# Layer-norm sums in fours, reordered fill work, and a context norm in pieces

**Trace summary.** The page is one execution under the profiler, slowest core; times in us unless marked ns, Lnnn a source line. Parts: engine busy times, 40 slices in busy tenths (PEclk is TensorE's granted clock), DMA queues, the critical chain, the costliest instruction groups (busy, mean ns, idle before and its releaser), DMA issues.

```text
span 3255.8 us, 39686 instructions
## 1 busy us (share of the span) xinstructions
PE 3064.0 (94%) x13201; PEld 2185.2 (67%) x13201; DVE 2132.0 (65%) x4320; ACT 950.2 (29%) x2504; POOL 1220.1 (37%) x1136
## 2 busy tenths in 40 slices
PE   9999999999999999999999999978989999987777
PEld 7698888887887888887885845534435855542224
DVE  7876789755555457765446596667565587577544
ACT  2320012211001002221003464335455465343333
POOL 1003545344434443443430154434443144444332
PEclk9999999999999999999999999999999999999999
DMA  9787989798998997788997899999999899999998
GB/s 363 255 287 280 371 345 351 259 349 308 352 350 342 359 349 255 264 333 311 365 339 261 331 420 420 421 419 404 417 421 391 313 416 420 421 421 422 421 421 358
DMA packets 252469, 1164.47 MB, mean 358 GB/s; under 512 B 27304, under 2 KB 34952, under 8 KB 186400
## 3 DMA queue, kind: packets, MB, share of 16 engines
q0 software_dynamic: 153792, 828.44, 63.1%
q1 hardware_dynamic: 98480, 334.10, 28.3%
q10 hardware_dynamic: 48, 0.05, 0.0%
HBM read 1161.39 MB, written 1.10 MB: 357 GB/s over the span
## 4 chain that ended last, share of the span: by engine, by line
PE 55%; DMA 14%; DVE 6%; ACT 4%; issue 2%; POOL 0%; SPq 0%; ACTq 0%; POOLq 0%; DVEq 0%
PE ps_a L1470 14%; PE ps_b L1533 14%; DMA ring<-in_peer_uv,idx 10%; PE ps_a L1541 7%; PE ps_b L786 5%; PE ps_a L773 3%; DMA arena<-in_peer_uv,idx 3%; ACT arena L1769 2%; DVE ring L2965 2%; PE ps_b L1291 1%; PE ps_b L1236 1%; PE ps_a L1291 1%; ACT L1769 1%; PE ps_b L795 1%; PE ps_b L1027 1%
## 5 line engine op out<-in xcount | busy, mean ns | idle before, releaser
L1470 PE MATMUL ps_a<-ring,arena 128*128 128x512 f32 x1728 | 818.7, 608 | 127.9 <-ACT arena L1769 127.0
L748 POOL DMA_INDIRECT ring<-in_peer_uv,idx x448 | 490.9, 1096 | 885.1 <-PE ps_a L1470 622.5
L2965 DVE SCALAR_TENSOR_TENSOR ring<-ring,h_tm 128x1024 f32<-128x1024 f32 x448 | 546.6, 1223 | 376.8 <-DMA ring<-in_peer_uv,idx 376.1
L711 POOL DMA_INDIRECT ring<-in_peer_uv,idx_now x512 | 577.2, 1127 | 410.0 <-DVE arena L2783 145.5
L1470 PEld LDWEIGHTS ps_a<-ring,arena 128*128 128x128 f32 x1728 | 308.5, 191 | 558.5 <-ACT arena L1769 284.4
L1533 PE MATMUL ps_b<-x_t,ring 128*128 128x256 f32 x2816 | 623.4, 380 | 1.3 <-ACT x_t L1769 0.8
L1533 PEld LDWEIGHTS ps_b<-x_t,ring 128*128 128x128 f32 x2816 | 532.7, 190 | 80.6 <-issue 3.5
L1769 ACT ACTIVATE arena<-ps_b 128x256 f32<-128x256 f32 (+3 forms) x218 | 99.1, 457 | 1207.7 <-PE ps_b L1533 788.3
L1541 PE MATMUL ps_a<-arena,ring 128*128 128x256 f32 x1408 | 318.7, 379 | 0.0
L2783 DVE SCALAR_TENSOR_TENSOR arena<-ring,h_tm 128x1024 f32<-128x1024 f32 x256 | 299.2, 1220 | 19.1 <-DMA ring<-in_peer_uv,idx_now 16.2
L1541 PEld LDWEIGHTS ps_a<-arena,ring 128*128 128x128 f32 x1408 | 267.2, 190 | 39.6 <-issue 3.5
(11 more groups left out here) (462 smaller groups left out, 3367.4 us busy)
## 6 DMA issues: line engine op xcount, KB each, us to landing
ring<-in_ffn SPq DMA_DIRECT2D x264, 512.0 KB
wring<-in_second_w SPq DMA_DIRECT2D x166, 512.0 KB
wring<-in_mix_w SPq DMA_DIRECT2D x120, 512.0 KB
ring<-in_ada_rows POOLq DMA_DIRECT2D x44, 512.0 KB, 6.7
ring<-in_second_w SPq DMA_DIRECT2D x12, 1024.0 KB
ring<-in_peer_uv,idx_now POOLq DMA_INDIRECT x512
ring<-in_peer_uv,idx POOLq DMA_INDIRECT x448
arena<-in_second_w SPq DMA_DIRECT2D x13, 512.0 KB
```

The source lines that it names most:

```text
L711: G.indirect_dma_start(rows[:, s, :], None, table, bass.IndirectOffsetOnAxis(ap=idx_now[:, half, s:s + 1], axis=0)).then_inc(rows_in[s], p ...
L748: G.indirect_dma_start(pairs[slot].rearrange("p c d -> p (c d)"), None, a["peer_uv"], bass.IndirectOffsetOnAxis(ap=idx[:, b, s:s + 1], axi ...
L1470: ins = mm(ps_a[:, b * D + j * 512:b * D + (j + 1) * 512], diags[:, at % DIAGS, :], pairs[at % PAIRS][:, 1, j * 512:(j + 1) * 512], start= ...
L2965: V.scalar_tensor_tensor(row, row, 1.0, h_tm[:, n // SLOTS, :], ALU.mult, ALU.mult, accum_out=dots[:, n % SLOTS:n % SLOTS + 1]).then_inc(d ...
```

**Timings so far.**

| | before |
|---|---|
| time, median (lowest to highest) | 3247.92 us (3243.96 to 3250.51) |
| profiled execution: its time, its span | 3257.73 us, 3255.8 us |
| TensorE matmul busy | 3064.0 us (94%) |
| VectorE busy | 2132.0 us (65%) |
| ScalarE busy | 950.2 us (29%) |
| GpSimd busy | 1220.1 us (37%) |
| chain that ended last: TensorE, DMA, VectorE, ScalarE | 55%, 14%, 6%, 4% |
| mean read from memory over the span | 357 GB/s |

**Reference program.**

```
def layer_norm(x, g, b):
    mu  = mean(x, -1)
    var = mean(square(x - mu), -1)
    return (x - mu) * rsqrt(var + 1e-5) * g + b

# first block, each layer
h = layer_norm(ALPHA * h + 0.5 * swiglu(h, ffn1...), ...)
h = layer_norm(ALPHA * h + mix, ...)                 # convolution, recurrence, pooling, then w_out
h = layer_norm(ALPHA * h + cross_attn(h, mem, ...), ...)
h = layer_norm(ALPHA * h + 0.5 * swiglu(h, ffn2...), ...)

# second block: the context of layer 1
hc = modulate(rms_norm(xc, norm1_gain[1]), csh1, csc1)
kc, vc = keys and values of hc
# each layer's second half: for each token 128 chosen expert rows u and v out of 16384
x = x + g2 * sum_k gate_k * gelu(u_k . h) * v_k
```

**Change tried.**

- The means of a norm come from two sums of four tiles: VectorE adds pairs and then the pairs (`quad`), and TensorE does two products for a mean instead of four. Where the residual follows an `acc_groups`, the first of the two products for the mean is put before the last group (`first_mean`).
- Of the 16 filler products, the first part shrinks from four to one (for modulation rows: from one group to none), and the second part is up to the eighth.
- The scaling by the reciprocal deviation starts with two single tiles, then three pairs.
- The products of zeros before the feed-forwards go; the first down products of a feed-forward start their banks instead. The loop over feed-forward tiles is rolled by one tile, in the same order of products.
- The context norm of the second block's second layer begins at slot 4 of the second 128 instead of 8, and its scaling and modulation are cut into four pieces of two tiles, one a slot; the key and value products move earlier too.

```
@@ -116,8 +116,8 @@
 PART_OUT, PART_BACK = TURNED + 1, TURNED + 3
 EARLY_PARTS = 1
 GATED_AT = {1: 0, 2: 1, 3: 1}
-CTX_RMS, CTX_MEAN, CTX_STD, CTX_NORM, CTX_MOD = (SLOTS + s for s in (8, 11, 14, 17, 19))
-CTX_K, CTX_V = (SLOTS + 22, SLOTS + 25), (SLOTS + 31, SLOTS + 35)
+CTX_RMS, CTX_MEAN, CTX_STD, CTX_NORM, CTX_MOD = (SLOTS + s for s in (4, 6, 8, 9, 11))
+CTX_K, CTX_V = (SLOTS + 15, SLOTS + 20), (SLOTS + 26, SLOTS + 32)
 CTX_TAKE, CTX_STATS, CTX_DEV, CTX_KEYS = (SLOTS + s for s in (38, 41, 44, 47))
 X_RMS, X_MEAN, X_STD, X_NORM, X_MOD = (SLOTS + s for s in (24, 27, 30, 39, 41))
 X_KEYS, X_VALUES = (SLOTS + 44, SLOTS + 46), (SLOTS + 48, SLOTS + 50)
...
@@ -140,6 +140,7 @@
 assert sum(MIX_SUMS) + FF_SLOTS == SLOTS
 
 
+SCALED = (0, 1), (1, 2), (2, 4), (4, 6), (6, 8)
 N_EARLY = 2 * P
 CONSTS = dict(ident=128, mean_d=128, rot=128, cos=256, sin=256, iota=16, rcount=512, restart=256)
 FIRST = dict(ln_g=32, ln_b=32, conv_w=6, lb=4, omlb=4, norm_g=4, pool_scale=2, pool_w=256)
...
@@ -1515,11 +1516,6 @@
             eng.wait_ge(x_masks_in, 32)
             eng.wait_ge(constants_set, 2)
 
-            def clear_sums():
-                for j in range(4):
-                    mm(ps_a[:, j * 512:(j + 1) * 512], zeros[:, 0:P], zeros[:, :], start=True, stop=False,
-                       skip_group_check=True)
-
             def feed_forward(h_ready):
 
                 def gate_up(ft, first=False):
...
@@ -1534,30 +1530,29 @@
                                      x_t[:, k, :], start=k == 0, stop=k == KT - 1)
                         ins.then_inc(ff_done[part], pe.adds(ff_done[part]))
 
-                def down(ft, last=False):
+                def down(ft, last=False, opens=False):
                     eng.wait_ge(hidden_done, pe.next(hidden_done))
                     eng.wait_ge(ff_in[2][ft % 2], pe.next(ff_in[2][ft % 2], 16))
                     for j in range(KT):
                         ins = mm(acc_t[:, j, :], fw[:, ft % 2, 2, j * P:(j + 1) * P], hidden[:, ft % 2, :],
-                                 start=False, stop=last, skip_group_check=True)
+                                 start=opens and j % 2 == 0, stop=last, skip_group_check=True)
                         if j == KT - 1:
                             ins.then_inc(down_done, pe.adds(down_done))
                         elif last and j % 2:
                             ins.then_inc(acc_done, pe.adds(acc_done))
 
                 gate_up(0, True)
+                mod_row_free()
+                gate_up(1)
                 if h_ready == h_have:
                     eng.wait_ge(sc_taken, pe.next(sc_taken))
-                    clear_sums()
-                mod_row_free()
+                down(0, opens=True)
                 per = {f"{n}_in_{s}": 16 * FT_STEP // 2 for n in ("gate", "up", "down") for s in range(2)}
                 with pe.loop(FT_TURNS, hidden_done=FT_STEP, gate_done=FT_STEP, up_done=FT_STEP, down_done=FT_STEP,
                              **per):
-                    for q in range(FT_STEP):
+                    for q in range(1, FT_STEP + 1):
                         gate_up(q + 1)
                         down(q)
-                gate_up(FT - 1)
-                down(FT - 2)
                 pe.skip(chunk_done, WR)
                 for arrived in weights_in:
                     pe.skip(arrived, 16)
...
@@ -1567,24 +1562,27 @@
                 pe.skip(mod_row_taken, 1)
                 down(FT - 1, True)
 
-            def mean_of_pairs(bank, ready):
-                for j in range(4):
+            def mean_of_quads(bank, ready, q0=0):
+                for q in range(q0, 2):
                     eng.wait_ge(ready, pe.next(ready))
-                    ins = mm(bank, mean_d, sq[:, 2 * j, :], start=j == 0, stop=j == 3)
+                    ins = mm(bank, mean_d, sq[:, 4 * q, :], start=q == 0, stop=q == 1)
                 return ins
 
-            def layer_norm(between, feeds=False, inside=None):
-                between(0, 4)
-                mean_of_pairs(ps_c[:, 0:T], resid_pairs).then_inc(mean_done, pe.adds(mean_done))
-                between(4, 8 if between == mod_row_between else 11)
-                if feeds:
-                    clear_sums()
+            def first_mean(j):
+                if j == KT - 1:
+                    eng.wait_ge(resid_quads, pe.next(resid_quads))
+                    mm(ps_c[:, 0:T], mean_d, sq[:, 0, :], start=True, stop=False)
+
+            def layer_norm(between, inside=None, summed=0):
+                between(0, 1)
+                mean_of_quads(ps_c[:, 0:T], resid_quads, summed).then_inc(mean_done, pe.adds(mean_done))
+                between(1, 8)
                 if between != mod_row_between:
                     mod_row_free()
                 if inside:
                     inside()
-                mean_of_pairs(ps_d[:, 0:T], square_pairs).then_inc(var_done, pe.adds(var_done))
-                between(8 if between == mod_row_between else 11, 16)
+                mean_of_quads(ps_d[:, 0:T], square_quads).then_inc(var_done, pe.adds(var_done))
+                between(8, 16)
 
             def mod_row_between(i0, i1):
                 if i0 == 0:
...
@@ -1688,9 +1686,9 @@
                     if k == 2:
                         eng.wait_ge(rec_done, pe.next(rec_done))
 
-                acc_groups(mix, ready=rec_ready, first=(0, 1, 6, 7, 2, 3, 4, 5))
+                acc_groups(mix, ready=rec_ready, first=(0, 1, 6, 7, 2, 3, 4, 5), inside=first_mean)
                 eng.wait_ge(z_done, pe.now(z_done, 0))
-                layer_norm(key_between)
+                layer_norm(key_between, summed=1)
                 for g in range(20, 24):
                     group(g, 2 * g + 2, x_t, h_take if g == 20 else None)
                 eng.wait_ge(z_done, pe.now(z_done, 0))
...
@@ -1737,10 +1735,10 @@
                 eng.wait_ge(z_done, pe.now(z_done, 0))
                 ca_outputs(0)
                 ca_outputs(1)
-                acc_groups(ca_o, ready=co_ready)
-                layer_norm(mod_row_between, True)
+                acc_groups(ca_o, ready=co_ready, inside=first_mean)
+                layer_norm(mod_row_between, summed=1)
                 feed_forward(h_take)
-                layer_norm(mod_row_between, l + 1 < L, finish if l == L - 1 else None)
+                layer_norm(mod_row_between, finish if l == L - 1 else None)
             pe.skip(h_done, KT)
 
 
...
@@ -1781,8 +1779,8 @@
                 eng.wait_ge(ms2_done, ac.next(ms2_done))
                 act(std[:, cols], ps_c[:, cols], ACT.Sqrt, bias=eps[:, 1:2]).then_inc(std2_done, ac.adds(std2_done))
 
-            def modulate(l, part, who, cols=ALL, first=None):
-                for k in range(KT):
+            def modulate(l, part, who, cols=ALL, first=None, tiles=range(KT)):
+                for k in tiles:
                     if k % 2 == 0:
                         eng.wait_ge(norm2_done, ac.next(norm2_done))
                     if first and k == KT // 2:
...
@@ -2163,8 +2161,8 @@
                         squares(ctx_t)
                     elif n == CTX_STD:
                         deviation()
-                    elif n == CTX_MOD:
-                        modulate(1, 0, 1)
+                    elif 0 <= n - CTX_MOD < 4:
+                        modulate(1, 0, 1, tiles=(2 * (n - CTX_MOD), 2 * (n - CTX_MOD) + 1))
                     elif n == CTX_TAKE:
                         qk_take(1, 4, True)
                         values_take(0, True)
...
@@ -2288,7 +2286,7 @@
                 eng.wait_ge(var_done, ac.next(var_done))
                 act(std[:, :], ps_d[:, 0:T], ACT.Sqrt, bias=eps[:, 0:1]).then_inc(std_done, ac.adds(std_done))
                 for k in range(KT):
-                    if k % 2 == 0:
+                    if any(k == k0 for k0, k1 in SCALED):
                         eng.wait_ge(scaled_done, ac.next(scaled_done))
                     act(x_t[:, k, :], r[:, k, :], ACT.Identity, scale=vec(cur, fc, "ln_g", n * KT + k),
                                          bias=vec(cur, fc, "ln_b", n * KT + k)).then_inc(h_done, ac.adds(h_done))
...
@@ -2446,12 +2444,16 @@
                     eng.wait_ge(ada_used, ve.now(ada_used))
                     tiles_done[0] += 1
 
-            def rms(src, cols=ALL):
-                n = cols.stop - cols.start
+            def rms_root(cols=ALL):
                 eng.wait_ge(std2_done, ve.next(std2_done))
                 V.reciprocal(std[:, cols], std[:, cols]).then_inc(dve_step, ve.adds(dve_step))
-                eng.wait_ge(dve_step, ve.now(dve_step))
-                for j in range(4):
+
+            def rms(src, cols=ALL, pairs_of=range(4)):
+                n = cols.stop - cols.start
+                if pairs_of[0] == 0 and len(pairs_of) > 1:
+                    rms_root(cols)
+                eng.wait_ge(dve_step, ve.now(dve_step))
+                for j in pairs_of:
                     V.tensor_tensor(h2[:, 2 * j:2 * j + 2, cols], src[:, 2 * j:2 * j + 2, cols],
```

(36 more changed lines are left out.)

**After the run.** Run time stayed within half a per cent, up by 0.32%.

The changed kernel takes 3258.52 us (median of 11, 3252.27 to 3262.74); the kernel before takes 3247.92 us (median of 11, 3243.96 to 3250.51). The ratio is 1.0032, 95% interval 1.0023 to 1.0041: 10.6 us slower, where 6 us faster was forecast.

The account below looks back on a forecast made before the run. The prediction took one serial chain through the whole program as the bound. Norms at 5 us plus the context norm at 2 us made 7 us, perhaps 1 us swallowed by late weights: 3242 us expected, range 3235 to 3250.

Parts of the forecast that it names:

- the mixer norms' term: First layer's mixer norm, fed by VectorE: nearly nothing gained; the second layer's was not mentioned.
- a slower outcome: Earlier context norm collides with second block's first slots, quads lengthen every variance: some 4 us, 3252 us; slower 0.13.
- The credited gains: Whole program: 5 us in the norms and 2 us from the context norm, 7 us before perhaps 1 us swallowed.
- The gains in the norms: Layer norms on the serial chain: 5 us in all, from cross-attention and feed-forward norms, nearly nothing from the first mixer norm.
- Each cross-attention norm: Both layers' cross-attention norms: about 1.3 us gained in each.
- an earlier mean: Cross-attention norm: with quad sums and no filler in front, the mean comes some 1.4 us sooner.
- a later variance: Cross-attention norm: two added sums of about 0.35 us, not quite repaid by two products fewer; 0.3 us lost.
- a first scaling of one tile: Cross-attention norm's scaling: starting with one tile instead of two (0.70 us) gives back 0.27 us.
- The four feed-forward norms: Feed-forward norms, where VectorE is already behind: 0.7 us gained in each.
- The context norm: Scaling (VectorE 2.50 us) and modulation (ScalarE 4.34 us), spread over slots, should fit between dots: 2 us credited.
- The zero products: They run while TensorE waits for squares, so removing them gives nothing there.
- The late feed-forward weights: Weights arriving after 1009 us, with 9.86 us of waiting, swallow perhaps 1 us of the gain.

**Why the prediction was wrong.**

**The main cause.** The change put the first mean product of a norm ahead of the last of the eight product groups that feed it. In the two mixer norms VectorE reaches the norm late, because its weighted sums wait for gathered rows. TensorE did not start the last group ahead of the waiting product: it stood 3.84 and 4.04 us in front of a group that needed nothing from VectorE. The groups ran afterwards at a mean granted clock of 0.57 and 0.60 and took 6.11 and 5.77 us (one that kept the full clock took 3.62 us), and VectorE, needing them, stood 6.62 and 6.28 us in turn. The wait and the slower group add up to 6.33 and 6.19 us; the two stages were 6.29 and 5.60 us longer than in an execution of the kernel before of typical length. With the product put back behind the group in the mixer norms alone, and all else left changed, the kernel took 3247.89 us, 1.000 times the time before (0.999 to 1.0009). With nothing but this order put into the kernel before, it took 3257.58 us, 1.003 times (1.002 to 1.004). The whole change took 3258.52 us, 10.6 us more than before, 1.0032 times. Both directions give the cause.

**The step that failed.** The prediction put the mixer norms' term at nothing: "nearly nothing" for the first layer's, because VectorE feeds it, and no word on the second layer's. For a slower outcome it thought of the variance and of collisions in the second block, 4 us in all. It had the fact that mattered, that VectorE is what this norm waits for, and did not ask what a wait on VectorE does to the products that stand behind it in TensorE's queue. That term measured some 6 us lost in each layer. The same order costs nothing where VectorE is early: in the second layer's cross-attention norm the early product took 0.43 us and waited for nothing.

The credited gains failed as well. With the product put back, the kernel lies within some 3 us of the time before, not 6 us below it.

**The gains in the norms, 5 us, were mis-sized.** Each cross-attention norm was credited with 1.3 us: 1.4 for an earlier mean, less 0.3 for a later variance, plus 0.27 for a first scaling of one tile. In the first layer the subtraction started 2.09 us after the last residual instead of 3.04: 0.95 us sooner, since the last mean product and its hand-over, put at 0.5 us, took 0.97 us. From there to the reciprocal it took 6.63 us instead of 5.41: 1.22 us lost. The first scaling gave 0.27 us, as expected. The sum is zero.

The run with the mixer norms' product put back parts the 1.22 us. In both its cross-attention norms TensorE stood 2.00 us for the last quad sum, because the filler that used to run there had been moved behind the mean. In the second layer the granted clock stayed at 1.00 behind that wait, and the way from the subtraction to the reciprocal took 6.04 us: 0.63 us lost to the two more sums. The prediction's own terms there, 0.35 us added twice and half of 2.01 us saved, would even have given a gain of 0.3 us. Measured, the last sum on VectorE came 0.92 us later (4.74 us after the start of the subtraction instead of 3.82), and the way from it through the variance products to the root on ScalarE was only 0.30 us shorter (0.79 instead of 1.09). In the first layer the clock was at 0.70 behind the same wait, the two modulation rows that now stand in front of the variance products took 5.14 us instead of 3.60, and the way took 6.64 us, 0.60 us more. At full clock such a norm gained 0.7 us.

The four feed-forward norms were credited with 0.7 us each. In the one at the end of the first layer the mean came 0.99 us sooner, the variance 0.63 us later, the scaling gave 0.27 us, and the residuals took 0.46 us longer, since the quad sum stands between them: 0.2 us gained. In the other three the same count gives nothing.

**The context norm.** Two microseconds were credited for cutting it into pieces. The pieces do run between the dots, and from the 128th slot to slot 246, where the second block's sums turn, three profiles with the norm in one piece have 304.36, 306.66 and 305.93 us, two with it spread 302.64 and 302.70: some 3 us less there. But the whole layer's slots, up to the first slot of the next, take 745.43, 747.04 and 747.43 us against 745.43 and 746.83, and from the first block's last norm to the end it is 1520.73, 1520.38 and 1523.05 us against 1520.08 and 1523.09. So no gain clear of the spread between executions is left at the end. That would fit a stage paced by expert rows (419 to 421 GB/s through most of it), but no run took the spreading by itself, and it stays open.

**The zero products** were credited with nothing. No run tests them alone, but the changed kernel without the early mean in the mixer norms equals the kernel before within its interval, so all the other parts together, these among them, are worth no more than some 3 us either way. What each of them is worth by itself stays open.

**The late feed-forward weights** were to swallow 1 us. They were read from a piece of 9.86 us in the chain of the kernel before, but that is the length of a transfer: TensorE's idle time at its end is 0.46 us. In the other four profiles TensorE waited 0.3 to 1.4 us for weights in that stage, the longest in the kernel before; whether such waits swallow a gain no run shows. A long piece of a chain is not a loss of that length.

**The profile that it all was read from** was an execution of 3257.73 us of a kernel that takes 3247.92 us. Its two stages from the mixer norm to the cross-attention norm, in which ScalarE started copies some 4 us late, took 99.17 and 97.50 us, against 92.05 and 92.34 in an execution of the same kernel of 3247.01 us. The prediction put no gain on those copies, so this did not bend the sum; but comparing its span with the span after (3255.8 and 3256.9 us) would have hidden the whole loss.

**What to carry to other kernels.**

With the early product, in the changed kernel and in the kernel before, TensorE stood 2.38 to 4.04 us at it while a whole group that needed nothing from VectorE stood behind. So moving a wait forward to hide a small product is free only where the producer is known to be early, and each place that shares the helper needs its own look at who arrives first. Where the producer is late, independent work belongs in front of the wait, and the price of putting it behind is the wait, a possible slower clock after it, and the wait of whoever needs that independent work. Filler taken out of a wait leaves the wait empty, as the 2.00 us in the cross-attention norms show. Before reading gains from a profile, compare its own time with the median; one off by more than the change is worth needs a second profile.

**What the hardware showed that was not expected.**

The length of a wait alone did not decide here whether TensorE's granted clock fell behind it. In the changed kernel it fell after waits of 3.84 us (0.57 in the stretch behind), 4.04 us (0.60) and 2.00 us (0.69). In the kernel before with only the early mean product added, it fell after one of 2.38 us (0.71) and stayed at 1.00 after one of 3.48 us. In the changed kernel with the mixer norms' product put back, it fell in the first layer (0.70) and stayed at 1.00 in the second, after the same wait of 2.00 us in the same norm. So a wait of 2 us can already cost more than itself, eight products taking 5.14 us in place of 3.60, or cost nothing more. What decided it these runs don't show.

The Trainium skill, "TensorE: Matmul & The Clock Gate", Part 1 (the HAM clock gate), says that the clock has only a half and a full level, that the half level is the default and that activity releases it. The stretch means between 0.57 and 0.71 agree with two levels that change within the stretch.
